# Expert stage: 24 of the first token tile's 128 gathered rows summed on VectorE, and the sum taken in by TensorE with one identity product

## The chip, the cores and the metric

One core of a Trainium2 chip. The metric is the device time of one launch in microseconds (us); the median of several runs is compared. Matmuls run on TensorE (PE), elementwise work on VectorE (DVE) and ScalarE (ACT); GpSimd (POOL) issues the gathers, SyncE (SP) the other transfers.

## The reference, cut to what matters

The reference is one layer of a token mixer with an expert stage behind it. The change is in the expert stage, `peer_ffn`. For 512 tokens, in four blocks of 128, each of eight heads picks 16 of 16384 experts per token, by two top-16 searches and one over their 256 sums. An expert is one row `u` and one row `v` of 1024 numbers:

```python
def block(xb):                                   # 128 tokens, n = 128
    q = (xb @ w_q).reshape(n, PEER_HEADS, 2, PEER_HALF)
    s = jnp.einsum('nhpq,hpkq->nhpk', q, sub_keys)
    sv, si = lax.top_k(s, PEER_TOPK)
    ...
    gate = jax.nn.softmax(cs, axis=-1)
    ue = jnp.take(u_emb, idx, axis=0)
    act = jax.nn.gelu(jnp.einsum('nhed,nd->nhe', ue, xb), approximate=False)
    ve = jnp.take(v_emb, idx, axis=0)
    return jnp.einsum('nhe,nhed->nd', gate * act, ve)
```

So each token needs 128 dot products with gathered `u` rows, and the sum of 128 gathered `v` rows, each with a coefficient of its own. The result is normed, scaled and added to the residual.

## The kernel before, in words

The layer runs in stages one behind the other; only the last one, `peer`, is touched. It starts near 1247 us in the profile (the first gather) and goes to the end.

**Tiling.** Four token tiles `t` of 128 tokens (one token per partition), eight heads each, 32 pairs `s` of tile and head in all. A pair has 16 slots, in four groups `q` of `GR = 4`. Slot `i` (0 to 511) is one gather: POOL's indirect DMA (L2274) brings for each of the 128 tokens one row of 2048 numbers, `u` and `v` side by side, 1 MB in all. "Block" below means such a gather.

**The ring.** In the first tile the blocks go into 12 buffers (`uv`) in turn. From block 128 on there are 16 (`uvx` has four more; their memory is that of the query operands of the first tile, so POOL waits at block 128 for the last query product). POOL issues strictly in order, and before a block it waits for the semaphore `s_vd` (L2273) until the block that had the buffer before has been used.

**One group, in order.** VectorE makes the four dot products of the `u` halves (L2437, `scalar_tensor_tensor` with an accumulated output, each waiting for the one before). ScalarE applies Gelu to the four numbers (L2346). VectorE multiplies with the four gates: the coefficients `gc` (L2443). ScalarE makes from each coefficient a 128x128 diagonal matrix, the identity times the coefficient per partition (L2351, `dg`, two sets in turn). TensorE multiplies each diagonal with the `v` half of its block, in two pieces of 512 columns, and adds it up in two PSUM banks over all 128 slots of the tile (L2548); the second piece's end counts `s_vd` up by one. The profile has two records per piece, so 16 per group of four.

**What else stands in these queues, in the first tile only.** The queries of all four tiles are made while the first tile's heads run. After the matmuls of each group TensorE makes a part of a later head's query product (L91 to L93, 12 matmuls a group while `s + 3 < 8`), and after group 0 of heads 1 to 5 the scores of head `s + 2` (L2529). ScalarE copies the query (L2321), rounds the next weights (L2315), and after group 0 copies the scores (L2329 to L2335) and takes the exponentials of the next gates (L2197), all ahead of the Gelu of group 1. VectorE forms the weights' low parts (L2403), and after the coefficients of groups 1, 2 and 3 does the routing of head `s + 2`: the two searches (`best`), the sums and third search (`pairs`), the expert numbers (`numbers`); after group 3 the gates of the next head. Each engine runs its list strictly in the order written.

**From the second tile on** the scores come back from DRAM, there is no query product, and the same loop runs over groups. Two pairs of PSUM banks alternate between tiles. `res` (1024 numbers per partition) takes the normed result of a tile, first written in the second tile's group 1 of its first head.

Of the kernel before, what the change touches and what calls it, by code (L numbers as in the profile page):

```python
# [15 lines left out]
ALU = mybir.AluOpType  # L16
# [4 lines left out]
D = 1024  # L21
# [21 lines left out]
SLOTS = HEADS * TOPK  # L43
# [1374 lines left out]
def scan(nc, sb, sem, g):  # L1418
    ident, bank, o_hi, o_lo, record, x_dram = (g[k] for k in ("ident", "bank", "o_hi", "o_lo", "record", "x_dram"))
    XC = NC - CC  # L1420
    NL = NE * XC // NC
    NS = NC - 2
    with ExitStack() as st:
# [31 lines left out]
        with nc.Block() as block:  # L1455
# [47 lines left out]
            def _(pool):  # L1503
# [18 lines left out]
                for j in range(NPAIR):  # L1522
# [10 lines left out]
                    if j:  # L1533
                        pool.wait_ge(s_h, NS * j)
                    pool.tensor_tensor(mt[:, :, :, :], i2[:, :].unsqueeze(1).unsqueeze(1).broadcast_to((P, NC, NDIR, HEAD)),
# [78 lines left out]
            def _(dve):  # L1614
# [37 lines left out]
                def step(j, c):  # L1652
                    dve.wait_ge(s_h, NS * j + c)
                    dve.tensor_tensor(hs[:, c + 1, :, :], bank[5][:, 128 * (c % 2):128 * (c % 2) + 128].rearrange(
# [52 lines left out]
            def _(pe):  # L1707
# [140 lines left out]
                def step(j, c):  # L1848
# [3 lines left out]
                    else:  # L1852
                        pe.wait_ge(s_hs, NS * j + c - 1)
                    for d in range(NDIR):
# [6 lines left out]
                def from_states(j):  # L1861
                    pe.wait_ge(s_hs, NS * j + NS)
                    pe.wait_ge(s_gc, 4 * j + 4)
# [342 lines left out]
def peer(nc, st, sb, sem, g):  # L2206
    bank, ident, h2h, h2l, wr, wor, gr, xt, gt2b, x2_dram, h2_dram, scores_dram = (g[k] for k in (
        "bank", "ident", "o_hi", "o_lo", "wraw", "wor", "gr", "xt", "gt2b", "x2_dram", "h2_dram", "scores_dram"))
# [4 lines left out]
    res = xt[:, 1, :]  # L2213
    RING, MORE = 12, 4
    GR = 4
    NQ = TOPK // GR
    NS = TT * HEADS
    own = ExitStack()
    rt = Router(own, sb)
    wh = sb(own, "wqh", [P, 2, KT, P], F32R)  # L2220
# [5 lines left out]
    gc = sb(own, "gc_", [P, 2, GR])  # L2226
# [13 lines left out]
         "iota_made", "best_found", "numbers_set", "gates_shifted", "gates_exp", "dve_chain_p", "u_used", "gelu_done",  # L2240
         "coefficients", "diagonal_made", "v_used", "h2_loaded0", "h2_loaded1", "x2_loaded", "peer_squares", "peer_ms",
         "peer_std", "peer_taken", "result_made", "out_stored"))
    s_hc = (s_hc0, s_hc1)
    s_sl = [sem(st, f"scores_loaded{k}") for k in range(SCR)]
    acc = lambda t, n: bank[(0, 6)[t % 2] + n]
# [5 lines left out]
    def ring(i):  # L2251
        c = row_slot[i]
        return uv[:, c, :] if c < RING else uvx[:, c - RING, :]
# [7 lines left out]
    with nc.Block() as block:  # L2261
# [47 lines left out]
        @block.scalar  # L2309
        def _(act):  # L2310
            def high(h, b):
                act.wait_ge(s_wq[b], 16 * h + 16)
                if h:
                    act.wait_ge(s_q, 2 * h - 1 + b)
                act.activation(wh[:, b, :, :], wr[:, b, :, :], ACT.Copy).then_inc(s_hi, 1)  # L2315

            def query(h, b):
                act.wait_ge(s_q, 2 * h + b + 1)
                if h:
                    act.wait_ge(s_s, 2 * h)  # L2320
                act.activation(qt_[:, b, :], bank[2 + b][:, :], ACT.Copy).then_inc(s_qc, 1)  # L2321
                if h + 1 < HEADS:
                    high(h + 1, b)

            def score(h):
                act.wait_ge(s_s, 2 * h + 1)
                if h >= SCR:
                    act.wait_ge(s_bt, h - SCR + 1)
                act.activation(rt.sc[:, h % SCR, :, :], bank[4][:, 0:256].rearrange("p (a k) -> p a k", a=2), ACT.Copy).then_inc(s_sc, 1)  # L2329
                if h:  # L2330
                    act.wait_ge(s_st, 16 * h)
                act.activation(later[:, 0, :], bank[4][:, 256:512], ACT.Copy).then_inc(s_sc, 1)
                act.wait_ge(s_s, 2 * h + 2)
                act.wait_ge(s_sc, 2 * h + 2)
                act.activation(later[:, 1:3, :].rearrange("p t n -> p (t n)"), bank[5][:, :], ACT.Copy).then_inc(s_la, 1)  # L2335

            def exp(s):
                act.wait_ge(s_x, s + 1)
                rt.exp(act, s).then_inc(s_e, 1)

            def gelu(n):
                q = n % NQ
                act.wait_ge(s_ud, GR * (n + 1))
                if n >= NQ:
                    act.wait_ge(s_gc, n - NQ + 1)
                act.activation(ge[:, GR * q:GR * q + GR], dt[:, GR * q:GR * q + GR], ACT.Gelu).then_inc(s_ge, 1)  # L2346
                act.wait_ge(s_gc, n + 1)
                if n >= 2:
                    act.wait_ge(s_vd, GR * (n - 1))
                for k in range(GR):  # L2350
                    act.activation(dg[:, n % 2, k, :], ident[:, :], ACT.Copy, scale=gc[:, n % 2, k:k + 1]).then_inc(s_dg, 1)  # L2351

            def squares(t):
                act.wait_ge(s_vd, SLOTS * (t + 1))
                act.wait_ge(s_s, 2 * HEADS)
                if t:
                    act.wait_ge(s_v, t)
                for n in range(2):
                    if t or n:
                        act.wait_ge(s_ssq, 2 * t + n)  # L2360
                    act.activation(sqs, acc(t, n)[:, :], ACT.Square, accum_out=rs[:, n:n + 1]).then_inc(s_ssq, 1)

            def root(t):
                act.wait_ge(s_v, t + 1)
                act.activation(rs[:, 2:3], rs[:, 2:3], ACT.Sqrt).then_inc(s_std, 1)

            high(0, 0)
            high(0, 1)
            for h in range(3):
                query(h, 0)  # L2370
                query(h, 1)
                score(h)
                if h == 1:
                    exp(0)
            for s in range(NS):
                t, h = divmod(s, HEADS)
                for q in range(NQ):
                    gelu(NQ * s + q)
                    if q == 1 and s == 0:
                        exp(1)  # L2380
                    if q == 0 and 1 <= s and s + 2 < HEADS:
                        query(s + 2, 1)
                        score(s + 2)
                    if q == 2 and s + 3 < HEADS:
                        query(s + 3, 0)
                    if h == 0 and t and q == 0:
                        squares(t - 1)
                    if h == 0 and t and q == 1:
                        root(t - 1)
                    if q == 0 and 1 <= s and s + 1 < NS:  # L2390
                        exp(s + 1)
            squares(TT - 1)
            root(TT - 1)

        @block.vector
        def _(dve):
# [31 lines left out]
            def dots(s, q):  # L2428
                t, h = divmod(s, HEADS)
                if h == 0 and q == 0:  # L2430
                    dve.wait_ge(s_hc[t % 2], 16 * (t // 2 + 1))
                for k in range(GR * q, GR * q + GR):
                    i = TOPK * s + k
                    dve.wait_ge(su[row_slot[i]], 16 * row_use[i])
                    if i:
                        dve.wait_ge(s_ud, i)
                    dve.scalar_tensor_tensor(junk[:, :], ring(i)[:, 0:D], 1.0, hc[:, t % 2, :], ALU.mult, ALU.mult,  # L2437
                                             accum_out=dt[:, k:k + 1]).then_inc(s_ud, 1)
                n = NQ * s + q
                dve.wait_ge(s_ge, n + 1)  # L2440
                if n >= 2:
                    dve.wait_ge(s_dg, GR * (n - 1))
                dve.tensor_tensor(gc[:, n % 2, :], ge[:, GR * q:GR * q + GR], rt.pe[:, s % ICR, GR * q:GR * q + GR],  # L2443
                                  ALU.mult).then_inc(s_gc, 1)

            def mean(t):
                dve.wait_ge(s_ssq, 2 * t + 2)
# [26 lines left out]
            for s in range(NS):  # L2474
                t, h = divmod(s, HEADS)
# [31 lines left out]
        def _(pe):  # L2507
# [30 lines left out]
            for s in range(NS):  # L2538
                t, h = divmod(s, HEADS)
                if h == 0 and t >= 2:  # L2540
                    pe.wait_ge(s_hx, 2 * (t - 1))
                for q in range(NQ):
                    for k in range(GR):
                        n = NQ * s + q
                        i = GR * n + k
                        pe.wait_ge(s_dg, i + 1)
                        for c in range(2):
                            mm = pe.matmul(acc(t, c)[:, :], dg[:, n % 2, k, :], ring(i)[:, D + 512 * c:D + 512 * c + 512],  # L2548
                                           start=h == 0 and q == 0 and k == 0, stop=h == HEADS - 1 and q == NQ - 1 and k == GR - 1)
                        mm.then_inc(s_vd, 1)  # L2550
                    if q == 0 and 1 <= s and s + 2 < HEADS:
                        score(s + 2)
                    if s + 3 < HEADS:
                        query(s + 3, q // 2, range(KT // 2 * (q % 2), KT // 2 * (q % 2) + KT // 2))
# [66 lines left out]
```

## Time and profile before

| | us |
|---|---|
| runs shown | 2604.24, 2605.2, 2593.76 |
| their median | 2604.24 |
| the profiled execution | 2607.89 |
| its span, first to last instruction | 2606.2 |
| TensorE busy | 2123.5 (81%) |
| VectorE busy | 1677.8 (64%) |
| ScalarE busy | 863.1 (33%) |
| GpSimd busy | 686.7 (26%) |
| mean granted TensorE clock | 0.903 |

The span is a sum over all stages. The share of an engine over the span says little of the expert stage; the slices, the stretches and the order of time do. In the rows below a line has the form: start, duration, engine, line of the kernel, operation, output and inputs, how many; in brackets the engine's idle time before it and what ended it. A busy TensorE is modelled: its matmuls overlap.

### The profile page before, as it was taken

The page shows a single profiled execution, that of the slowest core. Times are in us where ns is not written, and L with a number is a line of the kernel's source. Part 1 is how long each engine was busy: PE and PEld are TensorE (multiplying, and loading weights), DVE is VectorE, ACT ScalarE, POOL GpSimd, SP SyncE. Part 2 cuts the span into 40 slices and gives each one's busy share as a digit, 9 for nine tenths or more (in the row PEclk, how much of TensorE's full clock was granted, in tenths as well). Part 3 has the DMA queues.
Part 4 walks back from the last instruction along what each step waited for, and adds up shares of the span by engine and source line. Part 5 has one row for each costly group of instructions (what it writes and reads, how often), then busy time and mean ns, then how long its engine had stood idle before and what let it go on. Part 6 is the DMA issues. An engine that isn't in the chain of part 4 may idle for free.

```text
span 2606.2 us, 41261 instructions
## 1 busy us (share of the span) xinstructions
PE 2123.5 (81%) x16489; PEld 1334.7 (51%) x16489; DVE 1677.8 (64%) x3530; ACT 863.1 (33%) x1701; POOL 686.7 (26%) x576
## 2 busy tenths in 40 slices
PE   6899967788688999797899987777787777877776
PEld 2777745667578888676545533333333333323332
DVE  2589995289123444355776777777777777777764
ACT  4466652455523342323323222122131222222121
POOL 0000002000012121100434445444444444444441
PEclk9899988888678999798999989898988898899898
DMA  4467752623253343053899999999999999999995
GB/s 178 142 207 255 249 197 117 240 97 135 92 190 144 105 145 104 20 200 131 359 420 420 405 396 415 418 420 420 420 421 420 420 421 420 420 420 421 422 421 208
DMA packets 135887, 746.24 MB, mean 286 GB/s; under 512 B 17904, under 2 KB 25104, under 8 KB 69136
## 3 DMA queue, kind: packets, MB, share of 16 engines
q0 software_dynamic: 73728, 536.90, 49.7%
q1 hardware_dynamic: 60816, 204.61, 21.7%
q8 instruction: 130, 2.13, 0.3%
q10 hardware_dynamic: 1152, 2.10, 0.2%
q14 instruction: 61, 0.50, 0.1%
HBM read 685.76 MB, written 57.79 MB: 285 GB/s over the span
## 4 chain that ended last, share of the span: by engine, by line
DMA 30%; PE 12%; DVE 5%; issue 3%; ACT 2%; POOL 1%; DVEq 0%; ACTq 0%; POOLq 0%
DMA uvx<-in_uv_in,ic 28%; PE bank L2548 10%; DVE junk L2437 2%; DMA uv<-in_uv_in,ic 1%; POOL uvx L2274 1%; DMA scores_dram<-later 1%; PE bank L91 1%; PE bank L93 1%; PE bank L92 1%; ACT dg L2351 1%; PE bank L2529 1%; DVE wql L2403 0%; ACT ge L2346 0%; POOL uv L2274 0%; ACT L2346 0%
## 5 line engine op out<-in xcount | busy, mean ns | idle before, releaser
L2548 PE MATMUL bank<-uv,dg 128*128 128x512 f32 x1664 | 818.9, 650 | 205.2 <-ACT dg L2351 205.2
L2548 PEld LDWEIGHTS bank<-uv,dg 128*128 128x128 f32 x1664 | 336.7, 207 | 677.1 <-issue 404.8
L2274 POOL DMA_INDIRECT uv<-in_uv_in,ic x416 | 484.1, 1164 | 621.5 <-PE bank L2548 548.4
L2437 DVE SCALAR_TENSOR_TENSOR junk<-uv,gr 128x1024 f32<-128x1024 f32 x416 | 509.8, 1225 | 182.9 <-DMA uv<-in_uv_in,ic 153.5
L2346 ACT ACTIVATE ge<-dt_ 128x4 f32<-128x4 f32 x128 | 26.3, 206 | 946.9 <-DVE junk L2437 946.9
L2548 PE MATMUL bank<-uvx,dg 128*128 128x512 f32 x384 | 192.8, 660 | 51.0 <-ACT dg L2351 51.0
L2351 ACT ACTIVATE dg<-ident,gc_ 128x128 f32<-128x128 f32 x512 | 163.7, 390 | 29.4 <-DVE gc_ L2443 29.4
L2548 PEld LDWEIGHTS bank<-uvx,dg 128*128 128x128 f32 x384 | 78.6, 210 | 165.2 <-issue 94.3
L2437 DVE SCALAR_TENSOR_TENSOR junk<-uvx,gr 128x1024 f32<-128x1024 f32 x96 | 117.7, 1226 | 60.4 <-DMA uvx<-in_uv_in,ic 57.6
L2274 POOL DMA_INDIRECT uvx<-in_uv_in,ic x96 | 115.6, 1204 | 121.7 <-PE bank L2548 112.2
L91 PE MATMUL bank<-hx_hi,wzh 128*128 128x512 f32 x160 | 71.1, 444 | 30.4 <-DVE wzl L928 19.4
L869 POOL MEMSET uu<- 128x1920 f32 x4 | 6.8, 1698 | 324.8 <-POOLq L110 324.8
L91 PE MATMUL bank<-hc_hi,wh 128*128 128x256 f32 x216 | 67.8, 314 | 23.7 <-DVE wl L593 23.7
L91 PE MATMUL bank<-hx_hi,wh 128*128 128x512 f32 x216 | 84.4, 391 | 0.0
L92 PE MATMUL bank<-hx_lo,wh 128*128 128x512 f32 x216 | 84.4, 391 | 0.0
L93 PE MATMUL bank<-hx_hi,wl 128*128 128x512 f32 x216 | 84.0, 389 | 0.0
L1528 POOL TENSOR_TENSOR lv<-lk,ec 128x1536 f32<-128x1536 f32 x8 | 22.1, 2760 | 233.0 <-PE bank L1761 233.0
L2443 DVE TENSOR_TENSOR gc_<-ge,pe_ 128x4 f32<-128x4 f32 x128 | 20.8, 163 | 80.1 <-ACT ge L2346 80.1
L1289 DVE TENSOR_TENSOR gm<-gz,gt 96x124 f32<-96x124 f32 (+15 forms) x62 | 55.0, 888 | 21.7 <-ACT gt L1186 20.6
L92 PE MATMUL bank<-hx_lo,wzh 128*128 128x512 f32 x160 | 67.1, 420 | 0.0
L93 PE MATMUL bank<-hx_hi,wzl 128*128 128x512 f32 x160 | 66.7, 417 | 0.0
L1513 POOL MEMSET mge<- 128x64 f32 x1 | 0.2, 156 | 242.0 <-POOLq L110 242.0
(348 smaller groups left out, 4049.6 us busy)
## 6 DMA issues: line engine op xcount, KB each, us to landing
pair_record<-rec SPq DMA_DIRECT2D x40, 768.0 KB, 4.3
wt<-in_wrow_in SPq DMA_DIRECT2D x32, 512.0 KB, 4.4
wraw<-in_wpair_in SPq DMA_DIRECT2D x24, 512.0 KB, 3.6
xb<-pair_record SPq DMA_DIRECT2D x16, 768.0 KB, 6.1
wm<-in_wmod SPq DMA_DIRECT2D x4, 2048.0 KB, 20.9
wz<-in_wz_in SPq DMA_DIRECT2D x32, 256.0 KB, 3.2
wraw<-in_wq_in SPq DMA_DIRECT2D x16, 512.0 KB, 7.4
uv<-in_uv_in,ic POOLq DMA_INDIRECT x416, 28.2
```

Source lines behind the costliest of these rows:

```text
L91: tensor.matmul(out, w_hi, x_hi, start=first, stop=False)
L92: tensor.matmul(out, w_hi, x_lo, start=False, stop=False)
L93: return tensor.matmul(out, w_lo, x_hi, start=False, stop=last)
L1289: ch(dve.tensor_tensor(o, gz[:, :, 0:n, u:u + 1].broadcast_to((NU, 4, n, w)), gt[b][:, :, u:u + 1, n:HB].broadcast_to((NU, 4, n, w)), ALU. ...
L1528: pool.tensor_tensor(lv[:, :, :, :], lk[:, :, :, :], wide, ALU.mult).then_inc(s_kp, 1)
L2274: pool.indirect_dma_start(ring(i), None, g["uv_in"], bass.IndirectOffsetOnAxis(ap=ic[:, s % ICR, k:k + 1], axis=0)).then_inc(su[row_slot[i ...
L2346: act.activation(ge[:, GR * q:GR * q + GR], dt[:, GR * q:GR * q + GR], ACT.Gelu).then_inc(s_ge, 1)
L2351: act.activation(dg[:, n % 2, k, :], ident[:, :], ACT.Copy, scale=gc[:, n % 2, k:k + 1]).then_inc(s_dg, 1)
L2437: dve.scalar_tensor_tensor(junk[:, :], ring(i)[:, 0:D], 1.0, hc[:, t % 2, :], ALU.mult, ALU.mult, accum_out=dt[:, k:k + 1]).then_inc(s_ud, 1)
L2443: dve.tensor_tensor(gc[:, n % 2, :], ge[:, GR * q:GR * q + GR], rt.pe[:, s % ICR, GR * q:GR * q + GR], ALU.mult).then_inc(s_gc, 1)
L2529: mm = pe.matmul(bank[4 + t // 2][:, o:o + NKEYS], qt_[:, b, t * P:t * P + P], kt[:, 2 * h + b, :], start=True, stop=True)
L2548: mm = pe.matmul(acc(t, c)[:, :], dg[:, n % 2, k, :], ring(i)[:, D + 512 * c:D + 512 * c + 512], start=h == 0 and q == 0 and k == 0, stop= ...
```

## The change

In the first token tile the fourth block of groups 1, 2 and 3 of each head (24 blocks, `SHARED`) is no longer multiplied by a diagonal. VectorE multiplies its `v` half with the coefficient column and adds it to `res`, right behind the coefficients of the group; the first one writes `res`. ScalarE makes three diagonals for these groups instead of four. TensorE skips the blocks, but waits at each until its addition is done; at the last one, which is the tile's last slot, it multiplies `res` by the identity and adds that to the two banks, with which the tile's sum is complete. The count `s_vd`, by which POOL, ScalarE and VectorE know that a block has been used, still goes up in order: an added block is counted together with the block behind it, when that one's matmuls end (in the next group); the last one by the identity product.

```diff
--- before.py
+++ after.py
@@ -2215,6 +2215,9 @@
     GR = 4
     NQ = TOPK // GR
     NS = TT * HEADS
+    SHARED = [i for i in range(SLOTS) if i % GR == GR - 1 and i // GR % NQ]
+    shared = lambda i: i in SHARED
+    diagonals = lambda i: i - sum(x < i for x in SHARED)
     own = ExitStack()
     rt = Router(own, sb)
     wh = sb(own, "wqh", [P, 2, KT, P], F32R)
@@ -2240,6 +2243,7 @@
          "iota_made", "best_found", "numbers_set", "gates_shifted", "gates_exp", "dve_chain_p", "u_used", "gelu_done",
          "coefficients", "diagonal_made", "v_used", "h2_loaded0", "h2_loaded1", "x2_loaded", "peer_squares", "peer_ms",
          "peer_std", "peer_taken", "result_made", "out_stored"))
+    s_add = sem(st, "shared_added")
     s_hc = (s_hc0, s_hc1)
     s_sl = [sem(st, f"scores_loaded{k}") for k in range(SCR)]
     acc = lambda t, n: bank[(0, 6)[t % 2] + n]
@@ -2347,7 +2351,7 @@
                 act.wait_ge(s_gc, n + 1)
                 if n >= 2:
                     act.wait_ge(s_vd, GR * (n - 1))
-                for k in range(GR):
+                for k in range(GR - shared(GR * n + GR - 1)):
                     act.activation(dg[:, n % 2, k, :], ident[:, :], ACT.Copy, scale=gc[:, n % 2, k:k + 1]).then_inc(s_dg, 1)
 
             def squares(t):
@@ -2439,9 +2443,18 @@
                 n = NQ * s + q
                 dve.wait_ge(s_ge, n + 1)
                 if n >= 2:
-                    dve.wait_ge(s_dg, GR * (n - 1))
+                    dve.wait_ge(s_dg, diagonals(GR * (n - 1)))
                 dve.tensor_tensor(gc[:, n % 2, :], ge[:, GR * q:GR * q + GR], rt.pe[:, s % ICR, GR * q:GR * q + GR],
                                   ALU.mult).then_inc(s_gc, 1)
+                i = GR * n + GR - 1
+                if shared(i):
+                    dve.wait_ge(s_gc, n + 1)
+                    c = gc[:, n % 2, GR - 1:GR]
+                    if SHARED.index(i):
+                        dve.wait_ge(s_add, SHARED.index(i))
+                        dve.scalar_tensor_tensor(res, ring(i)[:, D:2 * D], c, res, ALU.mult, ALU.add).then_inc(s_add, 1)
+                    else:
+                        dve.tensor_scalar(res, ring(i)[:, D:2 * D], c, None, ALU.mult).then_inc(s_add, 1)
 
             def mean(t):
                 dve.wait_ge(s_ssq, 2 * t + 2)
@@ -2543,11 +2556,18 @@
                     for k in range(GR):
                         n = NQ * s + q
                         i = GR * n + k
-                        pe.wait_ge(s_dg, i + 1)
+                        if shared(i):
+                            pe.wait_ge(s_add, SHARED.index(i) + 1)
+                            if i == SHARED[-1]:
+                                for c in range(2):
+                                    mm = pe.matmul(acc(t, c)[:, :], ident[:, :], res[:, 512 * c:512 * c + 512], start=False, stop=True)
+                                mm.then_inc(s_vd, 1)
+                            continue
+                        pe.wait_ge(s_dg, diagonals(i) + 1)
                         for c in range(2):
                             mm = pe.matmul(acc(t, c)[:, :], dg[:, n % 2, k, :], ring(i)[:, D + 512 * c:D + 512 * c + 512],
                                            start=h == 0 and q == 0 and k == 0, stop=h == HEADS - 1 and q == NQ - 1 and k == GR - 1)
-                        mm.then_inc(s_vd, 1)
+                        mm.then_inc(s_vd, 2 if shared(i - 1) and i - 1 != SHARED[-1] else 1)
                     if q == 0 and 1 <= s and s + 2 < HEADS:
                         score(s + 2)
                     if s + 3 < HEADS:
```

## Rows read from the trace of the kernel before

**Rows 1.** The page's 40 slices of the span: DMA in tenths, and GB/s.
```profile
DMA  4467752623253343053899999999999999999995
GB/s 178 142 207 255 249 197 117 240 97 135 92 190 144 105 145 104 20 200 131 359 420 420 405 396 415 418 420 420 420 421 420 420 421 420 420 420 421 422 421 208
```

**Rows 2.** Stretches: length, busy per engine (instructions), granted clock, DMA share, GB/s.
```profile
core 0: us, PE busy (x) PEld busy (x) DVE busy (x) ACT busy (x) POOL busy (x), PEclk, DMA share, GB/s
1300.00:1400.00 100.00, 91.31 (x280) 50.33 (x279) 74.67 (x183) 27.15 (x65) 38.80 (x35) 0.98 1.01 420
1400.00:1500.00 100.00, 95.17 (x292) 52.11 (x292) 73.50 (x171) 26.81 (x65) 44.53 (x38) 1.00 1.00 411
...
1600.00:1700.00 100.00, 79.18 (x154) 32.72 (x155) 74.11 (x180) 26.51 (x64) 52.94 (x46) 0.88 1.01 416
```

**Rows 3.** ScalarE's order of time: the Gelus of one head, and the first and last head's.
```profile
1268.99 0.21 ACT L2346 ACTIVATE ge<-dt_ 128x4 f32<-128x4 f32 x1
...
1361.86 0.20 ACT L2346 ACTIVATE ge<-dt_ 128x4 f32<-128x4 f32 x1 [9.32 <-DVE junk L2437]
...
1370.81 0.38 ACT L2329 ACTIVATE sc_<-bank 128x256 f32<-128x256 f32 x1 [5.81 <-PE bank L2529]
...
1375.14 0.20 ACT L2346 ACTIVATE ge<-dt_ 128x4 f32<-128x4 f32 x1
...
1385.74 0.20 ACT L2346 ACTIVATE ge<-dt_ 128x4 f32<-128x4 f32 x1 [8.88 <-DVE junk L2437]
...
1394.29 0.21 ACT L2346 ACTIVATE ge<-dt_ 128x4 f32<-128x4 f32 x1 [5.42 <-DVE junk L2437]
...
1405.34 0.20 ACT L2346 ACTIVATE ge<-dt_ 128x4 f32<-128x4 f32 x1 [9.33 <-DVE junk L2437]
...
1491.60 0.20 ACT L2346 ACTIVATE ge<-dt_ 128x4 f32<-128x4 f32 x1 [8.25 <-DVE junk L2437]
```

**Rows 4.** VectorE's order of time in the same head.
```profile
1362.10 0.16 DVE L2443 TENSOR_TENSOR gc_<-ge,pe_ 128x4 f32<-128x4 f32 x1 [0.27 <-ACT ge L2346]
1362.18 1.23 DVE L2437 SCALAR_TENSOR_TENSOR junk<-uv,gr 128x1024 f32<-128x1024 f32 x1
...
1363.52 1.22 DVE L2437 SCALAR_TENSOR_TENSOR junk<-uv,gr 128x1024 f32<-128x1024 f32 x1
...
1375.38 0.16 DVE L2443 TENSOR_TENSOR gc_<-ge,pe_ 128x4 f32<-128x4 f32 x1 [7.96 <-ACT ge L2346]
1375.46 1.23 DVE L2403 TENSOR_TENSOR wql<-wraw,wqh 128x1024 fp32r<-128x1024 f32 x1
1376.61 0.29 DVE L2158 MAX8 sv<-sc_ 128x8 f32<-128x128 f32 x1
...
1409.66 1.23 DVE L2437 SCALAR_TENSOR_TENSOR junk<-uv,gr 128x1024 f32<-128x1024 f32 x1
```

**Rows 5.** Waits (total, times, longest), 1230 to 1560 us; landing of L2274's gathers, 1270 to 1500.
```profile
DVE gc_ L2443 <- ACT ge L2346: 52.9, 28, 9.6
...
DVE junk L2437 <- DMA uv<-in_uv_in,ic: 7.7, 5, 2.0
...
DMA to landing us min/median/max: 7.2/11.4/19.4
```

**Rows 6.** TensorE's order of time: the four blocks of a group.
```profile
1269.88 8.60 PE L2548 MATMUL bank<-uv,dg 128*128 128x512 f32 x16 [5.59 <-ACT dg L2351]
...
1386.62 7.13 PE L2548 MATMUL bank<-uv,dg 128*128 128x512 f32 x16 [0.66 <-ACT dg L2351]
```

**Rows 7.** Two short stretches (columns as in rows 2).
```profile
1464.00:1484.00 20.00, 19.34 (x57) 10.43 (x56) 17.93 (x50) 3.64 (x12) 9.34 (x8) 1.00 0.96 367
1508.00:1520.00 12.00, 12.00 (x25) 4.89 (x24) 10.75 (x29) 1.49 (x5) 5.28 (x6) 0.84 0.81 290
```

**Rows 8.** POOL's order of time: two gathers.
```profile
1394.03 1.03 POOL L2274 DMA_INDIRECT uv<-in_uv_in,ic  x1 [0.31 <-PE bank L2548]
...
1511.13 0.94 POOL L2274 DMA_INDIRECT uv<-in_uv_in,ic  x1 [9.49 <-PE bank L2548]
```

## The prediction

> **What bounds the kernel now.** I read the page's slices first. In the last twenty slices the memory rate stands at about 420 GB/s and hardly moves [rows 1]: the expert stage, from some 1247 us to the end, gathers 512 blocks of 128 rows, and from about 1550 us on it goes as fast as rows come. The change touches only the first token tile, about 1250 to 1600 us. There the table of stretches shows three engines near a limit at once [rows 2]: TensorE 91 to 95% busy, VectorE 74%, and the DMA rate already 420 and 411 GB/s. So the question is which of the three sets the pace of a head (16 gathered blocks, four groups of four).
>
> ScalarE's order of time answers it [rows 3]. One head runs from the Gelu of group 0 at 1361.86 to the next one at 1405.34: 43.48 us. From group 0 to group 1 it takes 13.28: the Gelu of group 1 stands on ScalarE behind copies that wait 5.81 us for the scores of a later head, which TensorE makes after the matmuls of group 0. The other three steps take 10.60, 8.55 and 11.05 us. From the first of the six heads, 1268.99, to the last, 1491.60, the mean period is 222.61 / 5 = 44.5.
>
> In VectorE's order of time [rows 4] every coefficient but that of group 1 comes a quarter of a microsecond after its Gelu, and what follows starts 0.08 us after the coefficient's start; the one long wait of the head is 7.96 us, for group 1. So VectorE runs without a pause from 1375.38 until the next group 0. The list of waits says the same of 1230 to 1560 us [rows 5]: VectorE waited 52.9 us for ScalarE's Gelu and 7.7 us, five times, for rows. Rows lie ready 7.2 to 19.4 us after their issue [rows 5], long before VectorE takes them. TensorE, for all its 95%, waits: 0.66 us for a diagonal before group 2 [rows 6]. Hence the pace of a head is one chain: VectorE's work from group 1 round to the next group 0, then the hop over TensorE and ScalarE to group 1.
>
> The DMA is full beside it by near coincidence, but it does run dry: 367 GB/s at 1464 to 1484 and 290 at 1508 to 1520 [rows 7]. Against 420 that is 20 x 53/420 + 12 x 130/420 = 2.5 + 3.7 = 6.2 us of lost transfer. In the second hole POOL waited 9.49 us for a released slot and issued a block at 1511.13 [rows 8]: 12 after the slot it reuses, so block 96, freed by the first matmul of group 1 of head 5. There is then no stock of issued transfers left. Whatever makes that release later makes all that follows later, since the rest runs at the DMA's rate.
>
> **The change part by part.** *24 additions on VectorE,* the fourth block of groups 1, 2 and 3 of each of eight heads. Each waits for its coefficient, then reads two 128x1024 f32 operands. Nearest rows [rows 4]: the dot product has the same opcode and shape and waits likewise for the one before it; start to start (1362.18 to 1363.52) it is 1.34 us. A two-operand pass that waits for nothing lets the next start 1.15 after it (1375.46 to 1376.61). So 1.15 to 1.34; I take 1.3, by the dot product's row, since the addition too has a wait ahead of it. The very first is a one-input product; I count it alike.
>
> Where do they fall? All three of a head stand behind the coefficients of groups 1, 2 and 3, ahead of the routing work and of the next dot products, in the stretch in which VectorE never pauses. The 7.96 us pause lies between groups 0 and 1, where no addition is. Nothing hides them: 3 x 1.3 = 3.9 us a head. The period goes from 43.5 to 47.4, and the same bytes a head then make 420 x 43.5 / 47.4 = 385 GB/s, so the DMA starves instead of filling. Up to the release of block 96, in group 1 of head 5, heads 0 to 4 have made 15 additions: 15 x 1.3 = **19.5 us** (17.3 to 20.1).
>
> *The additions after that,* nine in heads 5 to 7, cost nothing of their own: without query products those heads go faster than the rows come, and the time goes into VectorE's waits for rows (from 1600 to 1700 us the rate is 416 GB/s, set by the rows alone [rows 2]). If that cover failed they would cost 9 x 1.3 = 11.7.
>
> *24 blocks less on TensorE.* A group of four takes 7.13 us [rows 6], so a block 1.78; 24 less, and one product of the sum with the identity more, make 23 x 1.78 = 41 us of TensorE time. None of it lies on the chain: group 0, whose matmuls do, keeps its four. Value nothing; up to 1 us back where TensorE was late into a group. 24 diagonals of ScalarE go too: those of a group's fourth block, made after the one TensorE waits for, so nothing.
>
> *What the shorter work does to TensorE's clock.* Per head TensorE now pauses about 3.9 + 3 x 1.78 = 9.2 us more, of it several microseconds before group 0. In this trace the group of four that follows a 5.59 us pause took 8.60 us instead of 7.13 [rows 6]: at part of it the clock was at 1.2 GHz and not 2.4. Heads 2 to 5 had the full clock (1.00 granted in 1400 to 1500 [rows 2]). If the low clock meets group 0 of each of these four, the hop to group 1 grows by 4 x 1.47 = 5.9 us; if it falls elsewhere, nothing. I take half, **3 us**.
> The Trainium skill, page "TensorE: Matmul & The Clock Gate", section "HAM oscillation — how this bites in real kernels", says that waits between bursts of matmuls take the array back to its slower clock, once per burst; this trace agrees with it at 1269.88. By that rule a head pays each time, and the term would be its upper end, 5.9 us.
>
> *Later release.* The slot of an added block is no longer freed by its own matmul but together with the first matmul of the next group, which is about six microseconds later; POOL takes blocks strictly in order, so the three behind it wait as well. VectorE's margin is tightest for group 2's fourth slot: issued at 1394.03 [rows 8], wanted at 1409.66 [rows 4], 15.6 us. The issue comes at about 1399.7 in the old scale with the additions counted, the use 3.9 later: some 14 us left, against a median landing of 11.4 with a queue in front of it, and the queue gets shorter. So nothing in the chain. Behind block 96 the groups now come as three blocks and then one more, which opens gaps of about a microsecond: bounds 0 to 5, I take **1**.
>
> *New waits.* TensorE waits for the addition before it goes on to the query products; the addition ends some 1.5 us after the coefficient, the three remaining blocks last 5.35, so it never waits. VectorE's own wait for the previous sum was met a group ago.
>
> Sum: 19.5 + 3 + 1 = 23.5 us. The profiled execution took 2607.89 (its span 2606.2 and 1.7 around it), so 2631.4; the median of the runs shown is 2604.24, 3.65 lower: **2628 us**.
>
> **The rivals.** *A. The DMA already sets the pace, and the additions hide in it.* For: 420 GB/s in 1300 to 1400 [rows 2]. Against: VectorE hardly waits for a row there, and the DMA runs dry twice. Then the time moves by the gaps of the later release at most: 2604 to 2609.
>
> *B. TensorE sets the pace* (not slower). For: 95% busy. If it decided, a head would lose 3 x 1.78 = 5.3 us, but the rows allow only the two holes to close: 2604.24 - 6.2 = 2598. It decides from where TensorE's work per head, 4 x 7.13 for groups plus 48 query products and scores, exceeds VectorE's chain. Against: it waits 0.66 us before group 2 and is met by a diagonal just made at the next group 0.
>
> *C. The clock falls in every head and the holes open wide:* 19.5 + 5.9 + 5 = 30.4: 2635.
>
> *D. The later release starves VectorE.* If a landing takes its longest, 19.4 us [rows 5], where 14 are left, 5.4 us go in each of heads 1 to 5: 27 more, 2655. Against: the long landings come from a full queue, which the change empties.
>
> *E. The change does not do what it says,* e.g. the additions are taken up in VectorE's 7.96 us pause because the score hop moves with TensorE: then about 2604. It would need additions behind group 0, and there are none.
>
> **How the numbers follow.** Forecast, 19.5 with some of the small terms, 2618 to 2636 with C as its upper part: 0.76. D: 0.07. A and E together: 0.11. B: 0.06. The range leaves out B, a part of A and the far part of D: 2605 to 2645. What can be told from no change here is 0.5%, 13 us. Slower by more than that: the forecast except its lowest edge, and D, 0.78; within: A, E, B and that edge, 0.19; faster: only if the first tile is bound by something that I do not see, 0.03.
>
> **What would show it.** Right: the Gelu-to-Gelu period of heads 2 to 4 at 47 us or a little more; the steps to groups 2, 3 and 0 each longer by 1.3, the step from 0 to 1 by 0 or about 1.5; the first tile's DMA rate near 385 GB/s; additions of about 1.2 to 1.3 us; the rest of the stage as before, only later. The 7.96 us wait of VectorE unchanged would show that no addition hides there. Wrong: periods still at 43.5 us with the DMA at 420 (A), shorter ones with the holes gone (B), or waits of VectorE for rows inside heads 1 to 5 (D).

## The result and the profile after

| | before | after |
|---|---|---|
| median, us | 2603.45 (four runs, one more than shown above) | 2638.15 (four runs) |
| ratio | 1 | 1.0131, 95% interval 1.0105 to 1.0157 |
| profiled execution, its span | 2607.89, 2606.2 | 2638.94, 2637.2 |

The kernel got slower by 34.7 us, on the side that was forecast and inside the range (2605 to 2645), but ten more than the forecast's 2628. The mechanism was the forecast one, one chain over VectorE and the hop; two terms of the sum were too small.

The slices of after, to be read against [rows 1] (DMA busy in tenths, GB/s):

```profile
DMA  4367753623353422244998999999999999999994
GB/s 176 132 213 249 249 194 120 250 80 133 124 200 115 146 101 86 97 168 151 421 350 350 368 364 404 417 420 420 420 421 420 420 420 420 421 420 421 421 421 198
```

Four slices that stood at 420, 420, 405 and 396 GB/s are now 350, 350, 368 and 364; the next is 404 for 415, and from there on nothing has changed but that it all comes later. The stretches (length, busy of PE, PEld, DVE, ACT and POOL with instructions, granted clock, DMA share, GB/s) say it with the engines, against [rows 2]:

```profile
1300.00:1400.00 100.00, 76.76 (x215) 41.10 (x215) 71.79 (x164) 23.90 (x54) 30.75 (x29) 0.86 0.91 357
1400.00:1500.00 100.00, 81.59 (x237) 44.39 (x236) 73.24 (x161) 22.98 (x53) 37.45 (x34) 0.91 0.91 358
...
1600.00:1700.00 100.00, 74.47 (x149) 30.62 (x148) 76.66 (x187) 25.27 (x60) 47.52 (x43) 0.88 1.00 407
```

TensorE is less busy (77 to 82% for 91 to 95), its granted clock is lower (0.86 and 0.91 for 0.98 and 1.00), and the DMA carries 357 and 358 GB/s where it carried 420 and 411.

ScalarE's order of time shows where (start, duration, operation, idle before it). It is the head of [rows 3], one Gelu a group:

```profile
1365.83 0.20 ACT L2350 ACTIVATE ge<-dt_ 128x4 f32<-128x4 f32 x1 [10.98 <-DVE junk L2441]
...
1377.68 0.39 ACT L2333 ACTIVATE sc_<-bank 128x256 f32<-128x256 f32 x1 [8.71 <-PE bank L2542]
...
1382.02 0.20 ACT L2350 ACTIVATE ge<-dt_ 128x4 f32<-128x4 f32 x1
...
1393.93 0.21 ACT L2350 ACTIVATE ge<-dt_ 128x4 f32<-128x4 f32 x1 [10.49 <-DVE junk L2441]
...
1403.81 0.21 ACT L2350 ACTIVATE ge<-dt_ 128x4 f32<-128x4 f32 x1 [7.03 <-DVE junk L2441]
...
1416.33 0.21 ACT L2350 ACTIVATE ge<-dt_ 128x4 f32<-128x4 f32 x1 [11.09 <-DVE junk L2441]
```

The head takes 50.50 us instead of 43.48. The steps to groups 2, 3 and 0 are 11.91, 9.88 and 12.52, longer by 1.31, 1.33 and 1.47: about one addition each. The hop from group 0 to 1 is 16.19 instead of 13.28: the wait for the scores is 8.71 instead of 5.81.

VectorE in the same head, against [rows 4]; the last row is the group of all additions but the first (busy, mean ns):

```profile
1382.25 0.16 DVE L2447 TENSOR_TENSOR gc_<-ge,pe_ 128x4 f32<-128x4 f32 x1 [10.86 <-ACT ge L2350]
1382.45 1.28 DVE L2455 SCALAR_TENSOR_TENSOR xt<-uv,gc_,xt 128x1024 f32<-128x1024 f32 x1
1383.65 1.22 DVE L2407 TENSOR_TENSOR wql<-wraw,wqh 128x1024 fp32r<-128x1024 f32 x1
...
L2455 DVE SCALAR_TENSOR_TENSOR xt<-uv,gc_,xt 128x1024 f32<-128x1024 f32 x23 | 29.6, 1285 | 0.8
```

What followed the coefficient after 0.08 us follows it now after 1.40: an addition costs 1.32. VectorE's long wait, for the coefficient of group 1, is 10.86 us instead of 7.96, longer by what the hop is longer: no addition hides in it. And TensorE, against [rows 6], with a stretch of that time (columns as above):

```profile
1366.72 10.04 PE L2568 MATMUL bank<-uv,dg 128*128 128x512 f32 x16 [4.17 <-ACT dg L2355]
...
1366.00:1378.00 12.00, 11.28 (x29) 5.64 (x30) 5.01 (x9) 3.06 (x9) 5.18 (x5) 0.72 0.91 356
```

TensorE had paused 4.17 us, and the four blocks of group 0 took 10.04 us instead of 7.13, at a mean granted clock of 0.72: for a part of it the level was 1.2 GHz and not 2.4.

From the Gelus of both traces, the periods of the first tile's heads (us):

| head | before: period, hop 0 to 1 | after: period, hop 0 to 1 |
|---|---|---|
| 0 | 47.38, 13.50 | 50.99, 13.50 |
| 1 | 45.49, 14.95 | 50.28, 15.73 |
| 2 | 43.48, 13.28 | 50.50, 16.19 |
| 3 | 43.85, 13.28 | 49.04, 14.84 |
| 4 | 42.41, 13.28 | 48.93, 15.92 |
| 5 | 42.06, 14.08 | 46.89, 14.98 |
| 6 | 35.03, 5.60 | 37.51, 5.60 |
| 7 | 40.65, 10.13 | 40.06, 7.50 |
| sum | 340.35 | 374.20 |

The tile is 33.85 us longer. Of it the hops of heads 1 to 5 make 77.66 - 68.87 = 8.8, the other steps of heads 0 to 5 make 32.0 - 8.8 = 23.2, heads 6 and 7 together 1.9. The 23.2 are close to 17 additions of 1.32 and the first at some 0.7. From the second tile's first Gelu to the end it is 996.8 us before and 998.5 after, so the rest only comes later. What lies ahead of the stage, which the change doesn't touch, differs between executions: the first gather starts at 1246.76 in the profile before, at 1240.33 in that of after, and between 1231.79 and 1246.76 over all ten traces. The times of whole runs carry this scatter; periods inside the tile don't.

### The profile page after: what moved, and what is told of

It reads as the page before. It is cut to its first block, busy times and chain, and to the rows that moved or that the text cites. A ratio compares the mean times of both kernels' runs of the same rounds, so it can differ in the third digit from the quotient of the medians.

```text
span 2637.2 us, 41108 instructions
## 1 busy us (share of the span) xinstructions
PE 2116.0 (80%) x16397; PEld 1325.7 (50%) x16397; DVE 1706.8 (65%) x3554; ACT 855.6 (32%) x1677; POOL 677.3 (26%) x576
## 4 chain that ended last, share of the span: by engine, by line
DMA 27%; PE 11%; DVE 9%; issue 4%; ACT 2%; POOL 1%; another core or an unknown queue 0%; DVEq 0%; ACTq 0%; POOLq 0%
DMA uvx<-in_uv_in,ic 15%; DMA uv<-in_uv_in,ic 12%; PE bank L2568 9%; DVE junk L2441 4%; DVE xt L2455 1%; PE bank L2542 1%; POOL uvx L2278 1%; DVE wql L2407 1%; ACT dg L2355 0%; ACT ge L2350 0%; PE bank L91 0%; PE bank L92 0%; PE bank L93 0%; DVE gc_ L2447 0%; POOL uv L2278 0%
## 5 line engine op out<-in xcount | busy, mean ns | idle before, releaser
L2568 PE MATMUL bank<-uv,dg 128*128 128x512 f32 x1568 | 801.7, 670 | 232.4 <-ACT dg L2355 231.1
L2568 PEld LDWEIGHTS bank<-uv,dg 128*128 128x128 f32 x1568 | 327.7, 215 | 696.5 <-issue 428.6
L2278 POOL DMA_INDIRECT uv<-in_uv_in,ic x416 | 471.8, 1134 | 652.6 <-PE bank L2568 565.5
L2568 PE MATMUL bank<-uvx,dg 128*128 128x512 f32 x384 | 204.1, 692 | 60.1 <-ACT dg L2355 59.7
L2355 ACT ACTIVATE dg<-ident,gc_ 128x128 f32<-128x128 f32 x488 | 156.6, 390 | 29.4 <-DVE gc_ L2447 29.1
L2441 DVE SCALAR_TENSOR_TENSOR junk<-uvx,gr 128x1024 f32<-128x1024 f32 x96 | 117.6, 1225 | 62.1 <-DMA uvx<-in_uv_in,ic 58.7
L92 PE MATMUL bank<-hc_lo,wh 128*128 128x256 f32 x216 | 62.8, 291 | 0.0
```

What stands on the lines that cost most here:

```text
L92: tensor.matmul(out, w_hi, x_lo, start=False, stop=False)
L2278: pool.indirect_dma_start(ring(i), None, g["uv_in"], bass.IndirectOffsetOnAxis(ap=ic[:, s % ICR, k:k + 1], axis=0)).then_inc(su[row_slot[i ...
```

## The experiments

The theory: the additions lie on VectorE's chain at full price (1.32 us each), and TensorE, with less to do, runs more of group 0 at its lower clock, which lengthens the hop. Rivals: the clock alone; the later release of the slots. Ratios are to the kernel before, run beside each (median 2600.40 beside experiments 1 to 4, 2603.34 beside 5 to 8); the interval in brackets is the 95% one.

**1. The additions alone.** The kernel before, with

```diff
...
+                    if SHARED.index(i):
+                        dve.wait_ge(s_add, SHARED.index(i))
+                        dve.scalar_tensor_tensor(res, ring(i)[:, D:2 * D], c, res, ALU.mult, ALU.add).then_inc(s_add, 1)
...
+                        if shared(i):
+                            pe.wait_ge(s_add, SHARED.index(i) + 1)
                         pe.wait_ge(s_dg, i + 1)
```

> The kernel before, with the 24 additions into the unused sum and nothing else (TensorE still multiplies every block; it only waits for the addition before the fourth block of the groups concerned, so that the slot isn't freed too early). The sum is never taken in. Chain theory: each of the 18 additions up to the end of head 5 lies on VectorE's chain and costs 1.32 us (the trace after: 0.20 to the addition, 1.20 to the next, less 0.08), so 18 x 1.32 = 24 us, and the hop from the Gelu of group 0 to that of group 1 stays at about 13.3 to 14 us where TensorE's clock stays up: 2603 + 24 = 2627, range 2620 to 2633. Clock theory (the loss is TensorE's lower clock with less work): 2603 to 2608. Release theory (the loss is the later release of the added slots): 2603 to 2608.

Measured: ratio 1.0090 (1.0061 to 1.0119), 23 us (16 to 31). Head 2 in ScalarE's order of time, and TensorE's group 0 in it:

```profile
1365.73 0.20 ACT L2349 ACTIVATE ge<-dt_ 128x4 f32<-128x4 f32 x1 [10.87 <-DVE junk L2440]
1379.02 0.20 ACT L2349 ACTIVATE ge<-dt_ 128x4 f32<-128x4 f32 x1
1390.93 0.20 ACT L2349 ACTIVATE ge<-dt_ 128x4 f32<-128x4 f32 x1 [10.20 <-DVE junk L2440]
1400.87 0.20 ACT L2349 ACTIVATE ge<-dt_ 128x4 f32<-128x4 f32 x1 [6.79 <-DVE junk L2440]
1413.41 0.20 ACT L2349 ACTIVATE ge<-dt_ 128x4 f32<-128x4 f32 x1 [10.83 <-DVE junk L2440]
```

```profile
1366.62 7.13 PE L2562 MATMUL bank<-uv,dg 128*128 128x512 f32 x16 [1.18 <-ACT dg L2354]
```

The steps to groups 2, 3 and 0 are within 0.06 those of the changed kernel (11.91, 9.94, 12.54), the hop is that of before (13.29): TensorE paused 1.18 us ahead of group 0 and made it in 7.13. So two thirds of the loss are the additions alone, with all of TensorE's work still there; neither the clock nor the release explains them.

**2. Fewer products alone.** The changed kernel, without the additions; on TensorE's side:

```diff
-                            pe.wait_ge(s_add, SHARED.index(i) + 1)
-                            if i == SHARED[-1]:
-                                ...
                             continue
...
```

> The changed kernel without the additions: the 24 blocks are gathered and dotted but left out of the output, TensorE skips them, their slots are released late as in the changed kernel. Chain theory: no addition, so the steps to groups 2, 3 and 0 are those of before (10.6, 8.6, 11.0); what is left of the loss is the clock in the hop from group 0 to 1, 1 to 3 us in each of heads 1 to 5, and a little from the release: 2603 + 9 = 2612, range 2604 to 2617. Release theory: most of the 35 us stays, 2630. A theory by which TensorE set the pace: 2597 or less.

Measured: ratio 1.0018 (0.9996 to 1.0040), 4.7 us, not to be told from nothing by the interval, and below the 9 expected. The steps to groups 2, 3 and 0 are those of before. The hops of heads 1 to 5 are 16.34, 13.28, 14.97, 14.76 and 13.28, in sum 3.8 us more than before; where one is long, the slower group shows (head 3):

```profile
1403.30 8.83 PE L2553 MATMUL bank<-uv,dg 128*128 128x512 f32 x16 [2.00 <-ACT dg L2354]
```

So 24 blocks less on TensorE, 24 x 1.78 = 43 us of its work, buy no time at all, and TensorE didn't set the pace. Without the additions its pauses ahead of group 0 in heads 1 to 5 are shorter (0.44 to 6.04 us, with them 3.00 to 7.34) and the clock costs less.

**3. Early release.**

```diff
+                    if shared(row_prev[i]):
+                        pool.wait_ge(s_add, SHARED.index(row_prev[i]) + 1)
+                    else:
                         pool.wait_ge(s_vd, row_prev[i] + 1)
```

> The changed kernel, but POOL waits for the addition itself where the slot was an added block's, and not for the matmuls of the block behind it; the same output. Chain theory: the periods of heads 0 to 5 stay at 49 to 51 us, only gaps of the DMA in heads 6 and 7 may close: 0 to 5 us less than the changed kernel, 2634 to 2638. Release theory: 20 us or more less, about 2612.

Measured: ratio 1.0113 (1.0072 to 1.0154), median 2626.39. That is 29 us over before by the ratio, five less than the changed kernel, with intervals that overlap: the times alone don't tell the two apart. Heads 1 to 5 took 50.9 to 46.7 us with hops of 14.8 to 16.4: as expected, unchanged. The difference that its trace shows is in head 7. There the changed kernel's VectorE waited for rows:

```profile
1602.44 1.23 DVE L2441 SCALAR_TENSOR_TENSOR junk<-uv,gr 128x1024 f32<-128x1024 f32 x1 [0.85 <-DMA uv<-in_uv_in,ic]
1604.93 1.23 DVE L2441 SCALAR_TENSOR_TENSOR junk<-uv,gr 128x1024 f32<-128x1024 f32 x1 [1.26 <-DMA uv<-in_uv_in,ic]
```

With early release there is no wait in that group, and the head takes 37.55 us instead of 40.06. So by the traces the later release has a part, 2.5 us.

**4. TensorE kept busy.** The changed kernel, with

```diff
+                            else:
+                                for c in range(2):
+                                    pe.matmul(bank[6 + c][:, :], ident[:, :], hc[:, 0, 512 * c:512 * c + 512], start=True, stop=True)
                             continue
```

> The changed kernel, with a product of the same size (identity times the tokens, into a PSUM bank that the first tile doesn't use) in the place of each of 23 skipped blocks; the same output. Chain and clock theory: the additions stay, 24 us; TensorE keeps its clock for more of the time, so that the hop from group 0 to 1 falls from 15 to 16 towards 13.3 to 14.5 us, some 1 to 2 us a head over five heads: 2638 - 8 = 2630, range 2624 to 2636. If the clock had no part: 2638 or more.

Measured: ratio 1.0105 (1.0068 to 1.0141), median 2626.21: 27 us over before, seven less than the changed kernel by the ratio, with intervals that overlap. The same place of TensorE's order of time as above, and a stretch (columns as above):

```profile
1356.64 7.13 PE L2571 MATMUL bank<-uv,dg 128*128 128x512 f32 x16 [0.97 <-ACT dg L2355]
...
1356.00:1368.00 12.00, 11.36 (x44) 7.01 (x44) 5.00 (x9) 5.72 (x12) 5.72 (x5) 1.00 0.98 373
```

Clock 1.00, group 0 in 7.13 us. The hops of heads 1 to 5 are 15.92, 13.28, 13.29, 14.91 and 13.28, in sum 70.7 where the changed kernel has 77.7. So products of no use shorten the hops by 7.0 us, at the higher clock: that is the clock's part in the loss, by this trace. The times agree but don't show it by themselves. The hops of the other traces do: where TensorE has all its products they sum to 68.9, 68.3 and 69.3 (before, experiments 1 and 6), where 24 are gone beside the additions to 77.7, 76.6 and 76.6 (after, experiments 3 and 5).

**5. The changed kernel again,** beside the next three.

> The changed kernel once more, beside the runs that follow. Expected: 2600 + 30 to 38; in its trace the additions give 1.3 us in each of the steps to groups 2, 3 and 0, and the hops from group 0 to 1 are 13.3 to 16.4 us, other ones than in the first trace, since the stretches of low TensorE clock fall where they fall; they sum to 75 to 80 us over heads 1 to 5 (before: 68.9).

Measured: ratio 1.0132 (1.0096 to 1.0167), median 2638.36. Hops of heads 1 to 5: 14.78, 15.72, 16.35, 14.93 and 14.84, in sum 76.6: which head pays how much differs between executions, the sum hardly. Head 7 has its hop of 7.93 again.

**6. The later release alone.** The kernel before, with

```diff
-                        mm.then_inc(s_vd, 1)
+                        if not shared(i) or i == SHARED[-1]:
+                            mm.then_inc(s_vd, 2 if shared(i - 1) and i - 1 != SHARED[-1] else 1)
```

> The kernel before, with only the counting changed: the fourth block of groups 1, 2 and 3 in the first tile is counted as used together with the block behind it. No addition, all products. Chain theory: periods of 43.5 us as before; a few gaps of the DMA: 0 to 4 us slower. If the late release has a larger part of its own (the run with early release was some 9 us faster than the changed kernel): 6 to 10 us slower, with waits of VectorE for rows in heads 6 and 7.

Measured: ratio 1.0001 (0.9979 to 1.0022). The periods of heads 2 and 3 are 43.50 and 43.85, those of before. Alone it costs nothing that the runs can tell (some 5 us either way). In its trace head 7 is 2.2 us longer than before, 42.88, and VectorE waits there 9.7 us for rows and not 7.3, so whether the 2.5 us of experiment 3 need the additions beside them stays open.

**7. Additions in the pause.** The place is put to the test: only the blocks of

```diff
-    SHARED = [i for i in range(SLOTS) if i % GR == GR - 1 and i // GR % NQ]
+    SHARED = [i for i in range(SLOTS) if i % GR == GR - 1 and i // GR % NQ == 0 and 1 <= i // TOPK <= 5]
```

The product of the sum then comes in group 0 of head 5 and is no longer the last of the tile's sum.

> Only five additions: the fourth block of group 0 of heads 1 to 5, which stands ahead of the dot products of group 1, in the stretch where VectorE then waits 8 us for the Gelu of group 1. Chain theory: hidden, the other steps stay at 10.6, 8.6, 11.0, and the hop gets shorter by up to the block's 1.78 us in heads 1 to 4 (in head 5 the product of the sum takes its place): hop 11.5 us, heads 41.7 us; by then the DMA's rate bounds, so 0 to 6 us faster than before. A theory by which an addition costs its 1.3 us wherever it stands: 6.6 us slower.

Measured: ratio 0.9972 (0.9952 to 0.9993), median 2598.32 to 2603.34 beside it: 7 us faster than the kernel before (2 to 12 by the interval, 5 by the medians), the only one here that is faster. Head 2 on VectorE and ScalarE:

```profile
1356.86 0.16 DVE L2447 TENSOR_TENSOR gc_<-ge,pe_ 128x4 f32<-128x4 f32 x1 [0.28 <-ACT ge L2350]
1357.06 1.29 DVE L2455 SCALAR_TENSOR_TENSOR xt<-uv,gc_,xt 128x1024 f32<-128x1024 f32 x1
...
1368.43 0.16 DVE L2447 TENSOR_TENSOR gc_<-ge,pe_ 128x4 f32<-128x4 f32 x1 [4.93 <-ACT ge L2350]
```

```profile
1356.62 0.21 ACT L2350 ACTIVATE ge<-dt_ 128x4 f32<-128x4 f32 x1 [9.32 <-DVE junk L2441]
1363.86 0.38 ACT L2333 ACTIVATE sc_<-bank 128x256 f32<-128x256 f32 x1 [4.39 <-PE bank L2542]
1368.19 0.21 ACT L2350 ACTIVATE ge<-dt_ 128x4 f32<-128x4 f32 x1
```

The addition stands ahead of the dot products of group 1, and VectorE still waits 4.93 us for the Gelu (before 7.96). TensorE has one block less ahead of the scores, so ScalarE waits 4.39 us for them and not 5.81, and the hop is 11.57: shorter by 1.71, the block's price. Heads 2 and 3 take 41.77 us, the other steps are those of before. The DMA gives 421 GB/s in 1400 to 1500 (before 411). Heads 1 to 4 gain 6.6 us by their periods, but heads 6 and 7 give 5.0 of them back, since VectorE waits for rows in head 6 for 6.7 us (total, times, longest), where before it waited 1.2:

```profile
DVE junk L2441 <- DMA uv<-in_uv_in,ic: 6.7, 7, 1.3
```

So the DMA's rate holds the gain down, as expected. In this one trace the tile is only 1.7 us shorter; what makes the rest of the measured gain isn't shown.

**8. Five additions behind group 1.** As 7, with `== 1` for `== 0`.

> The same number, five, but the fourth block of group 1 of heads 1 to 5, which stands where VectorE never pauses. Chain theory: the step from group 1 to 2 goes from 10.6 to 11.9 us in each, the others stay, TensorE's clock may take 0 to 1 us a head from the hop: 5 x 1.3 = 6.6, so 5 to 11 us slower than before. A theory by which the place doesn't matter: the same as the run with the additions in the pause.

Measured: ratio 1.0039 (1.0013 to 1.0064), 10 us slower. Head 2 on ScalarE:

```profile
1361.31 0.20 ACT L2350 ACTIVATE ge<-dt_ 128x4 f32<-128x4 f32 x1 [9.33 <-DVE junk L2441]
...
1374.59 0.21 ACT L2350 ACTIVATE ge<-dt_ 128x4 f32<-128x4 f32 x1
1386.51 0.21 ACT L2350 ACTIVATE ge<-dt_ 128x4 f32<-128x4 f32 x1 [10.49 <-DVE junk L2441]
```

The step from group 1 to 2 is 11.92 instead of 10.60, and the hops of heads 1, 4 and 5 are longer by 1.0, 1.3 and 3.0. In heads 4 and 5 that is not a slow group 0. TensorE, with one block less in group 1, pauses 3.70 us ahead of group 2 in heads 2, 3 and 4 (before 0.66). Group 2 then takes 7.13, 8.83 and 10.15 us, the last at a mean granted clock of 0.70. Behind the two slow ones TensorE doesn't pause again and comes late into the next head's group 0, in head 5 4.82 us after the Gelu (before 1.80):

```profile
1478.41 10.15 PE L2568 MATMUL bank<-uv,dg 128*128 128x512 f32 x16 [3.70 <-ACT dg L2355]
...
1500.87 7.03 PE L2568 MATMUL bank<-uv,dg 128*128 128x512 f32 x16
```

In head 1 the pause ahead of group 0 is that of before (3.91), so the 1.0 there isn't put down to the additions. The same number of additions, one group further on, turns 7 us of gain into 10 us of loss. The place on VectorE is not all of these 17 us: of the loss about half (5.5 us in the trace) is VectorE's steps and half the hops, and part of the gain is TensorE's block taken off the hop.

## Why the prediction held, and where it was off

- *What bounds the kernel: one chain over VectorE and the hop, not TensorE at 95% and not the DMA at 420 GB/s.* Held. Experiment 2 takes 43 us from TensorE and gains nothing; experiment 1 adds work to VectorE alone and loses 23 us.
- *The price of an addition, 1.3 us, and that nothing hides it behind groups 1, 2 and 3.* Held: 1.32 a step, and experiments 7 and 8 show that it is the place that counts.
- *The term for additions, 19.5 us up to block 96.* The term itself held: up to the end of head 4 the trace of experiment 1 has 19.9 us more than before. But the additions alone made 22.4 by the Gelus and 23 by the ratio, some 3 more. "The additions after that cost nothing" is the step that failed. It counted on VectorE's waits for rows to cover them in heads 5 to 7. Before there is no such wait in head 5, and there are these in heads 6 and 7 (total, times, longest):

```profile
DVE junk L2437 <- DMA uv<-in_uv_in,ic: 1.2, 1, 1.2
...
DVE junk L2437 <- DMA uv<-in_uv_in,ic: 7.3, 7, 1.4
```

So the cover was there in head 7 alone. In experiment 1 VectorE waits for no row in heads 5 to 7; heads 5 and 6 took 3.2 and 2.5 us more than before, and head 7 gave 3.1 back.
- *The clock, 3 us with 5.9 as the upper end.* Mis-sized: 8.8 us by the hops of the first trace, 7.8 by the second, 7 by experiment 4. The upper end itself was too low. It came from one row in which 8.60 us were taken for 7.13; here group 0 took up to 10.04, since more of it fell into the stretch of low clock (mean granted clock 0.71 over that group, 0.83 over the one of 8.60). That the hop would pay in about half of the heads was wrong as well: all five paid in the first trace, 0.8 to 2.9 more than before. The Trainium skill, page "TensorE: Matmul & The Clock Gate", section "HAM oscillation — how this bites in real kernels", tells of a loop in which the burst of each round starts at the slower clock again, because of the wait ahead of it. The trace of after agrees, with a slow group 0 in five of five heads (8.69 to 10.04 us); that of experiment 2, with shorter pauses, in three of five; in experiment 8 one of three groups behind equal pauses of 3.70 us was not slow.
- *The later release, 1 us.* About right in kind: 2.5 us in head 7 by the traces, and alone nothing that the times can tell. Rival D, which had VectorE wait for rows in heads 1 to 5, didn't come: there is no such wait in them.
- *The DMA rate near 385 GB/s.* It was 357, since the period is 50.5 and not 47.4: 420 x 43.5 / 50.5 = 362.
- Together: 23 + 8 + 2.5 = 33.5 for a measured 34.7, where the forecast had 19.5 + 3 + 1. The agreement is closer than the parts are known, as each comes from another execution.

What stays open is the split of the last few microseconds: the intervals of experiments 1, 3 and 4 overlap, and their parts are read from single traces.

## What to carry to other kernels

Look for the engine that never pauses, not for the one with the largest busy share: here VectorE at 74% set the pace beside TensorE at 95%. Work moved to such an engine cost its full price here wherever the engine had no pause. The same addition in the stretch in which the engine waits cost nothing that the runs show, and took TensorE's block off the path too. Taking work from TensorE can lengthen the path, when its pauses grow and a burst behind one runs at the lower clock: the burst on the path itself, or an earlier one after which TensorE comes late into it.

## What the runs showed of the hardware

- An addition with its coefficient read from memory, 128x1024 f32, took 1285 ns on average, where the dot product of the same opcode, with a constant in that place and an accumulated output, took 1225 (which of the differences makes the 60 ns isn't shown); the form with one tensor input (the first of the 24) took 0.75 us:

```profile
1278.50 0.75 DVE L2457 TENSOR_SCALAR xt<-uv,gc_ 128x1024 f32<-128x1024 f32 x1
```

- Four blocks on TensorE took 7.13 us behind pauses of 0.97 and 1.18 us, 8.83 behind 2.00, 10.04 behind 4.17, and 8.60 behind 5.59; behind the same 3.70 us they took 7.13, 8.83 and 10.15 in three heads of experiment 8. A longer pause was not always followed by a slower group.
